# Projections of a GLA and forgetting-attention decoder step: forget gates as one wide block, sample rows in every block, gate blocks moved to the middle

### What is the reference?

```python
# GLA layer: q, k, v, g (and a rank-16 gate z)
proj = h @ w_in
q, k, v, g, z = jnp.split(proj, [DK_TOT, 2 * DK_TOT, 2 * DK_TOT + DV_TOT, 2 * DK_TOT + 2 * DV_TOT], axis=-1)
...
# shared keys, values and forget gates (H_B = 16 columns)
u = rms_norm(x) * (1 + scale) + shift
p = u @ w_kv
k = rms_norm(p[..., :D_B].reshape(B, L, H_B, HD_B)) * k_norm
v = p[..., D_B:2 * D_B].reshape(B, L, H_B, HD_B)
logf = jax.nn.log_sigmoid((p[..., 2 * D_B:] + b_f).astype(jnp.float32))
...
# forgetting attention: query and gate
proj = h @ w_in
q = rms_norm(proj[..., :D_B].reshape(B, L, H_B, HD_B)) * q_norm * (HD_B ** -0.5)
g = proj[..., D_B:]          # enters as silu(g)
```

### What does the change do?

The forget gates of all tokens are projected with the weight as the stationary operand into four units of 512 tokens, turned back by 16 transposes, and passed through one chain of VectorE and ScalarE operations; one transfer stores them. The samples' unit is rows of 512 columns in every block; where the block is turned, four transfers store it element by element into the turned layout. In fox the two gate blocks stand between the two query blocks, and the running sums of the forget gates go with the last block. In kv and fox the first quarter of the input is loaded, modulated and split ahead of the first weight block.

```diff
+        wide_logf = plan[-1].kind == "logf"
+        if wide_logf:
+            p_logf, HB = plan[-1], g.HB
+            W = NT * HB
+            gates_T, ps_gates = aux[0:HB, 0:T], g.bank[5][:, 0:W]
+            x_gates, a_gates = stage[:, 0:W], stage[:, W:2 * W]
+            x_gates_s, a_gates_s = small[0:NS, 0:HB], small[0:NS, HB:2 * HB]
+            gates_kept, gates_turned, gates_chain = sem("gates_kept"), sem("gates_turned"), sem("gates_chain")
+            gates_exp, gates_ln, gates_made, gates_stored = sem("gates_exp"), sem("gates_ln"), sem("gates_made"), sem("gates_stored")
+        full_blocks = n_blocks - wide_logf
...
+        def gates_products(pe, three_passes):
+
+            p, n = p_logf, p_logf.base
+            for G in range(NG):
+                pe.wait_ge(evac_done, UB * n + G + 1)
+                for k in range(K):
+                    if G == 0:
+                        pe.wait_ge(w_ready, K * n + k + 1 + K)
+                    mm = three_passes(g.bank[G][:, :], (w_hi[:, k, 0:P], w_lo[:, k, 0:P]),
+                                      (h_hi[:, k, G * NB:(G + 1) * NB], h_lo[:, k, G * NB:(G + 1) * NB]), k == 0, k == K - 1)
+                mm.then_inc(ps_full, 1)
+            pe.wait_ge(evac_done, UB * n + LINES)
+            for k in range(K):
+                three_passes(g.bank[LINES][:, 0:HB], hs_rows(k), (w_hi[:, k, 0:HB], w_lo[:, k, 0:HB]),
+                             k == 0, k == K - 1).then_inc(w_free, 1)
+            for t in range(NT):
+                if t % R == 0:
+                    pe.wait_ge(gates_kept, t // R + 1)
+                mm = pe.transpose(ps_gates[:, t * HB:(t + 1) * HB], gates_T[:, t * P:(t + 1) * P], g.ident[0:HB, 0:HB])
+            mm.then_inc(gates_turned, 1)
+
+        def gates_values(dve):
+
+            p, n = p_logf, p_logf.base
+            for G in range(NG):
+                dve.wait_ge(ps_full, NT * n + G + 1)
+                dve.tensor_copy(gates_T[:, G * NB:(G + 1) * NB], g.bank[G][0:HB, :]).then_inc(gates_kept, 1)
+            by_tile = lambda a: a.rearrange("p (t h) -> p t h", h=HB)
+            dve.wait_ge(gates_turned, 1)
+            dve.wait_ge(stored[0], 16 * ROUNDS * n + 16)
+            dve.tensor_tensor(by_tile(x_gates), by_tile(ps_gates), p.bias.unsqueeze(1).broadcast_to([P, NT, HB]), ALU.add)\
+               .then_inc(gates_chain, 1)
+            dve.wait_ge(w_free, K * n + K + K)
+            dve.tensor_tensor(x_gates_s, g.bank[LINES][0:NS, 0:HB], p.bias[0:NS, :], ALU.add).then_inc(gates_chain, 1)
+            dve.wait_ge(gates_chain, 2)
+            dve.scalar_tensor_tensor(a_gates, x_gates, -1.0, x_gates, ALU.mult, ALU.max).then_inc(gates_chain, 1)
+            dve.scalar_tensor_tensor(a_gates_s, x_gates_s, -1.0, x_gates_s, ALU.mult, ALU.max).then_inc(gates_chain, 1)
+            dve.wait_ge(gates_ln, 2)
+            dve.scalar_tensor_tensor(g.logf_all[:, 0:W], x_gates, 0.0, a_gates, ALU.min, ALU.subtract).then_inc(gates_made, 1)
+            dve.wait_ge(stored[LINES], 64 * n + 64)
+            dve.scalar_tensor_tensor(stage_s[0:NS, 0:HB], x_gates_s, 0.0, a_gates_s, ALU.min, ALU.subtract).then_inc(gates_made, 1)
+            dve.wait_ge(gates_made, 2)
+            dve.tensor_copy(g.logf_s[0:NS, :], stage_s[0:NS, 0:HB]).then_inc(gates_made, 1)
+
+        def gates_logs(act):
+
+            act.wait_ge(gates_chain, 4)
+            act.activation(a_gates, a_gates, ACT.Exp, scale=-1.0).then_inc(gates_exp, 1)
+            act.activation(a_gates_s, a_gates_s, ACT.Exp, scale=-1.0).then_inc(gates_exp, 1)
+            act.wait_ge(gates_exp, 2)
+            act.activation(a_gates, a_gates, ACT.Ln, bias=g.one[:, :]).then_inc(gates_ln, 1)
+            act.activation(a_gates_s, a_gates_s, ACT.Ln, bias=g.one[0:NS, :]).then_inc(gates_ln, 1)
+
+        def gates_store(sp):
+
+            sp.wait_ge(gates_made, 1)
+            sp.dma_start(p_logf.out.rearrange("(t p) h -> p t h", p=P), g.logf_all[:, 0:W].rearrange("p (t h) -> p t h", h=HB))\
+                .then_inc(gates_stored, 16)
+            sp.wait_ge(gates_made, 3)
+            sp.dma_start(p_logf.out_s, stage_s[0:NS, 0:HB]).then_inc(gates_stored, 16)
...
-                        if sums and p.base == 1:
+                        if sums and p is plan[-1]:
                             sums_store(sp, t)
                     if gate and p.base == g.HA - 1:
                         piece_store(sp, pieces)
                     sp.wait_ge(evac_done, UB * (p.base + j) + UB + LINES)
-                    if p.turned:
-                        c = NB // P * NS
-                        sp.dma_start(p.out_s[:, ds(j * c, c)], stage_s[:, 0:c]).then_inc(stored[LINES], 16)
-                    else:
-                        sp.dma_start(p.out_s[:, ds(j * p.width, p.width)], stage_s[0:NS, 0:p.width])\
-                            .then_inc(stored[LINES], 16)
+                    for m in range(NB // P):
+                        part_s = stage_s[0:NS, m * P:(m + 1) * P]
+                        if p.turned:
+                            dst = p.out_s[:, ds(j * (NB // P * NS) + m * NS, NS)].rearrange("p s -> s p")
+                            sp.dma_start(dst, part_s, allow_slow_non_contiguous=True).then_inc(stored[LINES], 16)
+                        else:
+                            sp.dma_start(p.out_s[:, ds(j * p.width + m * P, P)], part_s).then_inc(stored[LINES], 16)
...
-                    load_w(plan[0], 0)
                     for G in range(NG):
+                        if G == 1:
+                            load_w(plan[0], 0)
                         sp.dma_start(h_lo[:, :, G * NB:(G + 1) * NB].bitcast(F32),
                                      turned_x.rearrange("(k p) t -> p k t", p=P)[:, :, G * NB:(G + 1) * NB])\
                             .then_inc(part_loaded[G], 16)
...
-                    if p.turned:
-                        for m in range(NB // P):
-                            for k in range(K):
-                                w_part = (w_hi[:, k, m * P:(m + 1) * P], w_lo[:, k, m * P:(m + 1) * P])
-                                mm = three_passes(g.bank[LINES][:, m * NS:(m + 1) * NS], w_part,
-                                                  (hs_hi[:, k, 0:NS], hs_lo[:, k, 0:NS]), k == 0, k == K - 1)
-                                if m == NB // P - 1:
-                                    mm.then_inc(w_free, 1)
-                    else:
-                        for k in range(K):
-                            w_part = (w_hi[:, k, 0:p.width], w_lo[:, k, 0:p.width])
-                            three_passes(g.bank[LINES][:, 0:p.width], hs_rows(k), w_part,
-                                         k == 0, k == K - 1).then_inc(w_free, 1)
+                    for k in range(K):
+                        w_part = (w_hi[:, k, 0:p.width], w_lo[:, k, 0:p.width])
+                        three_passes(g.bank[LINES][:, 0:p.width], hs_rows(k), w_part,
+                                     k == 0, k == K - 1).then_inc(w_free, 1)
...
+                if turned_x is not None:
+                    part_high(act, 0)
                 split_high(plan[0], 0)
                 if turned_x is not None:
-                    part_high(act, 0)
                     part_high(act, 1)
...
+                if turned_x is not None:
+                    part_values(dve, 0)
                 split_low(plan[0], 0)
                 if turned_x is not None:
-                    part_values(dve, 0)
                     part_values(dve, 1)
                 if gate:
...
         plan = [group("headnorm", w, 0, 1, g.q_fox[:, 0:NB], g.q_fox_s[:, 0:NB], norm=norm, scale=float(g.HD) ** -0.5),
-                group("headnorm", w, 1, blocks - 1, g.q_fox[:, NB:], g.q_fox_s[:, NB:], norm=norm),
-                group("silu", w, blocks, blocks, g.sg_foxT, g.sg_fox_sT, turned=True)]
+                group("silu", w, blocks, blocks, g.sg_foxT, g.sg_fox_sT, turned=True),
+                group("headnorm", w, 1, blocks - 1, g.q_fox[:, NB:], g.q_fox_s[:, NB:], norm=norm)]
         projection_phase(nc, g, "fox", g.x1, g.x1_s, g.mod_fox, g.mod_fox + g.K, plan,
```

More of the change, by code:

```diff
@@ L277, in projection_phase @@
         p.base, p.chain0, p.help0 = n, chain, helped_n
-        p.chain_per = {"headnorm": 3, "logf": 4}.get(p.kind, 0)
-        p.help_per = {"silu": 1, "headnorm": 2, "logf": 1}.get(p.kind, 0)
+        p.chain_per = {"headnorm": 3}.get(p.kind, 0)
+        p.help_per = {"silu": 1, "headnorm": 2}.get(p.kind, 0)
         n, chain, helped_n = n + p.blocks, chain + p.chain_per * UB * p.blocks, helped_n + p.help_per * UB * p.blocks
@@ L309, in projection_phase @@
         ps_full, evac_done = sem("ps_full"), sem("evac_done")
-        helped, help_chain, dve_chain = sem("act_helped"), sem("act_help_chain"), sem("dve_chain")
+        helped, dve_chain = sem("act_helped"), sem("dve_chain")
         loads_done, loads_fixed = sem("loads_done"), sem("loads_fixed")
@@ L614, in _ @@
                     w2_load(sp)
```

(38 more changed lines are left out.)

### Where does the old version spend its time?

How to read it: one execution, slowest core, us unless ns; L and a number is a source line. 1 busy time by engine, 2 the same in 40 slices (tenths; PEclk the granted TensorE clock), 3 DMA queues, 4 the chain that set the end, 5 groups by cost and what they waited for, 6 DMA issues and landing times. The chain is left out here.

```text
span 3335.7 us, 44733 instructions
## 1 busy us (share of the span) xinstructions
PE 3055.9 (92%) x16452; PEld 2203.0 (66%) x16452; DVE 1544.2 (46%) x3622; ACT 998.0 (30%) x1596; POOL 751.0 (23%) x427
## 2 busy tenths in 40 slices
PE   6589999998899968999969999889999999997799
PEld 2378787886677857888868888744444444443557
DVE  1632223211777638431137621177676767772433
ACT  0411222211555643210262211024433334433100
POOL 1310000000000002000002000247766766767000
PEclk7688989998899989999859998779999999998899
DMA  9521112212576533211032211232133213311774
GB/s 341 169 78 70 51 73 83 73 46 99 166 226 193 163 115 136 73 71 47 29 120 78 75 73 38 84 112 85 39 103 106 87 40 99 103 33 52 269 229 129
DMA packets 265625, 355.09 MB, mean 106 GB/s; under 512 B 24044, under 2 KB 156140, under 8 KB 265377
## 3 DMA queue, kind: packets, MB, share of 16 engines
q1 hardware_dynamic: 263060, 344.10, 31.0%
q0 software_dynamic: 2304, 8.39, 0.7%
q10 hardware_dynamic: 72, 0.07, 0.0%
HBM read 250.15 MB, written 102.10 MB: 106 GB/s over the span
## 5 line engine op out<-in xcount | busy, mean ns | idle before, releaser
L2210 POOL TENSOR_TENSOR at_p_sum<-at_p_sum,at_p 128x1024 f32<-128x1024 f32 (+3 forms) x264 | 541.6, 2052 | 94.5 <-ACT at_p L2066 82.8
L2066 ACT ACTIVATE at_p<-psum 128x1024 f32<-128x1024 f32 (+1 forms) x320 | 286.9, 897 | 512.8 <-PE psum L1906 510.4
L2112 DVE CUSTOM_DVE_ANT_0 psum<-psum,at_f_wide 128x512 f32<-128x512 f32 (+3 forms) x640 | 376.8, 630 | 0.0
L1986 PE MATMUL psum<-at_p,at_v 128*64 128x512 f32 (+3 forms) x1280 | 305.6, 556 | 0.1
L637 PE MATMUL psum<-kv_w_hi,kv_h_hi 128*128 128x512 f32 (+1 forms) x640 | 244.9, 383 | 17.5 <-DVE kv_h_lo L543 17.5
L638 PE MATMUL psum<-kv_w_lo,kv_h_hi 128*128 128x512 f32 (+1 forms) x640 | 244.9, 383 | 0.0
L639 PE MATMUL psum<-kv_w_hi,kv_h_lo 128*128 128x512 f32 (+1 forms) x640 | 244.9, 383 | 0.0
L974 POOL TENSOR_TENSOR kv_hs_lo<-kv_stage,kv_hs_hi 128x64 fp32r<-128x64 f32 x1 | 0.3, 320 | 1068.2 <-ACT kv_hs_hi L725 1068.2
L637 PE MATMUL psum<-gla_w_hi,gla_h_hi 128*128 128x512 f32 x512 | 201.2, 393 | 0.0
L638 PE MATMUL psum<-gla_w_lo,gla_h_hi 128*128 128x512 f32 x512 | 200.1, 391 | 0.0
L639 PE MATMUL psum<-gla_w_hi,gla_h_lo 128*128 128x512 f32 x512 | 199.9, 390 | 0.0
(11 more groups left out here) (442 smaller groups left out, 6527.5 us busy)
## 6 DMA issues: line engine op xcount, KB each, us to landing
mod_w<-in_ada_w SPq DMA_DIRECT2D x12, 2048.0 KB, 17.9
at_f_wide<-F SPq DMA_DIRECT2D x32, 512.0 KB, 5.9
at_page<-in_cache_k SPq DMA_DIRECT2D x32, 512.0 KB, 3.5
gla_w_raw<-in_gla_w_in SPq DMA_DIRECT2D x6, 2048.0 KB, 8.2
mod_w<-in_kv_ada_w SPq DMA_DIRECT2D x4, 2048.0 KB, 10.2
v_gla<-gla_stage SPq DMA_DIRECT2D x32, 256.0 KB, 2.0
sg_gla<-gla_stage SPq DMA_DIRECT2D x32, 256.0 KB, 2.0
gl_sg<-sg_gla SPq DMA_DIRECT2D x16, 512.0 KB, 4.1
```

The lines of the kernel that those rows point to most:

```text
L1986: mm = pe.matmul(bank_o[half[a], skip:NB], v[u][:, i, half[a]], p_tile[e % PT][:, a, skip:NB], start=(i == 0), stop=(i == R * G + R - 1), ...
L2066: act.activation(p_tile[e % PT][:, :, skip:NB], pair_of(bank_st[e % 2])[:, :, skip:NB], ACT.Exp)\
L2112: op = dve.tensor_tensor_reduce(pair_of(at(n))[:, a, 0:w], pair_of(at(n))[:, a, 0:w], f_wide[:, a, c * NB:c * NB + w], 1.0, -3.0e38, ALU.s ...
L2210: pool.tensor_tensor(p_sum[s][:, :, skip:NB], p_sum[s][:, :, skip:NB], p_tile[e % PT][:, :, skip:NB], ALU.add).then_inc(p_added, 1)
```

### What were the times without the change?

| what | value |
|---|---|
| median of 3 runs | 3336.11 us (3332.48 to 3336.53) |
| profiled execution | 3337.32 us |
| its span | 3335.7 us |
| PE busy | 3055.9 us (92%) |
| VectorE busy | 1544.2 us (46%) |
| ScalarE busy | 998.0 us (30%) |
| mean granted TensorE clock | 0.923 |

### What did the forecast say?

TensorE was taken to set the pace in the projections. Turned blocks 47, forget gates 45 and the starts of kv and fox 8, less 4 for element-wise stores, gave 96 us: 3240 us, range 3222 to 3262.

### Did it help?

Change in run time: -3.1%.

The kernel takes 3230.06 us in the median of three runs (3224.74 to 3237.28) against 3336.11 us: a ratio of 0.9687, 95% interval 0.9655 to 0.9719, 106 us faster.

A forecast was written before the change was run, and what follows sets the result against it.

The forecast's parts named there:

- The samples' unit as rows: Turned blocks: rows cost 5.4 us instead of 21.7 (gla) and 18.9 (fox), freeing about 16 us twice and 13 us.
- The end of fox: The gate block that ended fox adds some 2 us of gain, estimated, since a headnorm unit's tail is longer.
- The forget gates: Narrow block of about 1635 to 1722 us replaced by wide products, samples, transposes, one chain and store: about 45 us gained.
- The start: Start of kv and fox: input's part before the 4.9 us weight split, TensorE starts on first slice; 4 us each.
- The element-wise stores: Turned blocks' stores of 1,024 elements each may hold the store queue, despite four store buffers; 4 us taken off.
- The feared case: Sixteen element-wise stores block the queue over 30 us per turned block, TensorE stalls in all four: 3345 us; slower 0.03.

### Why the prediction held, and which terms missed

The forecast was 3240 us, 96 us faster; 3230 us were measured, inside the range.

**The main cause** is that two kinds of narrow matmul left TensorE's path: the forget gates' 408 matmuls of 16 columns, and 96 of 8 columns for the samples in each of four turned blocks. Under them TensorE was hardly idle (busy for 79 of 81 us in the gates), but its granted clock fell to 0.50, 1.2 GHz, and a narrow matmul then took 0.21 us, nearly as long as one of 512 columns at full clock (0.226 us). In the traces the gates gave 54.7 us, the samples 29.8 us in gla and 21.7 us in fox. Two runs confirm both: with only the gates' products put back as narrow ones the kernel took 3283.7 us; with only the samples' narrow units and their stores put back, 3281.6 us.

**In the gates more than half is the clock.** With 256 instead of 16 columns in each of the same prompt matmuls the granted clock stayed at 1.00 and the kernel took 3244.8 us, 39 us less, although each matmul did 16 times the work. The kernel before shows the same within one unit, where a matmul of 8 columns took 0.108 us while the clock was 1.00 and 0.208 us once it was 0.50. The rest goes with their number, 408 instead of 136 with the samples and the transposes. The merged chain of ScalarE and VectorE operations, which removes 32 table loads of 1.28 us, is not the reason: it was in place in the run of 3283.7 us.

A weight load of 128 columns comes with every narrow matmul. By the Trainium skill, "TensorE: Matmul & The Clock Gate", section "LDWEIGHTS (loading the stationary operand)", a load lasts about the number of its columns over 1.2 GHz, which gives an estimate of 107 ns for 128. The narrow pace of 0.108 us at a clock of 1.00 agrees with this, while at 0.50 the pace is 0.208 to 0.213 us. That it is the load which sets this pace is not shown: a load's own record lasts 0.19 us at 1.00 and 0.33 us at 0.50, overlapping the next, and no run changed the loads alone.

**The samples' unit as rows** was forecast to give 16 us at each of two boundaries in gla and 13 us between fox's gate blocks; it gave 14.9 and 13.3. The size held; of the causes named, one did not. The cost of the narrow unit was laid to its matmuls, to the slow clock behind it and to a wait for the next weight, but TensorE was busy for all 27.00 us of a window around the boundary in fox, and its waits have no entry there or at gla's. The 96 matmuls alone took 16.8 us in fox (2024.27 to 2041.09), and the next nine wide ones came 0.44 us apart, instead of 0.226, before the clock was back, 2 us more. In gla the 21.7 us also held a product of the decay gate, which lengthens every fourth unit by 1.3 us (6.71 instead of 5.44) before and after and so was not to be gained.

**The end of fox** was put at some 2 us, and gave 8.4. The mis-sized term is the tail of before: 16.7 us lay between the last prompt unit and the samples' evacuation, as the narrow unit ran there at half clock too (63 matmuls in 13.00 us at 0.50); the headnorm tail of now takes 8.2 us. The forecast gave no row for the 2 us and named only the longer tail of a headnorm unit. Between the two gate blocks the two evacuations had stood 0.33 us apart (2042.54 and 2042.87), as VectorE's weight split, 5.12 us from 2037.51, held up the first; at fox's end no split follows.

**The forget gates** were put at about 45 us and gave 54.7. The wide form was charged 22 us of products, 7 for the samples and the transposes, 7 for the chain of values and 6 for the store; the last three had no row behind them, and all three were too long. Samples and transposes took 3.7 us instead of 7 (1625.6 to 1629.3), the chain 4.3 instead of 7, and the exposed store cost 1.7 us and not 6: from the last gate operation to fox's first fill it is 4.9 us of idle now against 3.3 before.

**The start**, with the input's first quarter ahead of the weight, was put at 4 us each and gave 2.9 in kv and 4.7 in fox. No run put this order back alone. The reason given, that VectorE gets tight, fits the traces: kv's first matmul came 4.3 us earlier, but the first unit's evacuation came no earlier, as VectorE had the same splits to do ahead of it, and TensorE then waited 0.6 us for a buffer. The other 0.8 us of kv was not traced.

**The element-wise stores** were charged 4 us for the store queue, and cost TensorE nothing in the trace. They do hold the queue: 6.2 us for four behind gla's first turned block, and with the weight's load behind them the next block's first store went out 6.6 us after its evacuation (312.04 to 318.66). Four store buffers of 5.4 us, 21.8 in all, cover that. The feared case, over 30 us of a blocked queue per block, did not come. What the order in fox buys was not in the sum at all: with the gate blocks last, the kernel took 3243.9 us, 10 to 14 us more, since the stores' landing, 10.9 us of wait, then stands ahead of the attention. The Trainium skill says in "DMA: Bandwidth & Descriptors", section "Rules for kernel authors", that a non-contiguous last dimension becomes one descriptor per element; the trace agrees, with packets under 512 bytes up by 15,936, from 24,044 to 39,980, where sixteen such transfers, 16,384 elements, came in.

The misses of the end, the gates and the stores add up to 6.4 + 9.7 + 4 = 20 us; less the 1.1 us that each gla boundary gave short, 18 us, which is the distance from the 96 us forecast to the 114 us of the traces' sum. So these misses ran the same way, and the forecast stands closer to the medians' 106 us than to the traces. Why the medians show 8 us less than the sum was not settled; the runs of the kernel after spread over 12.5 us.

### What carries over to other kernels?

Do not cost a narrow matmul by its columns: here one of 8 took 0.108 us and one of 256 took 0.119, both at full clock, and one of 512 took 0.226. Where a product has a narrow side, put it on the stationary operand, so that fewer matmuls stream many columns each, and turn the small result back; and look at the granted clock of the stretch, since a busy TensorE can run at half of it. A store that must turn small rows element by element was free here in the middle of a phase and cost its landing at the end, so the block that needs it should not be the last. Where an estimate leans on the distance between two operations, check that neither was held up by something else in its engine's order, as the evacuation behind the weight split was.

### What was not expected of the hardware?

Sixteen times the columns made each matmul faster: 0.119 us with 256 columns against 0.210 us with 16, with as many weight loads, as the granted clock was 1.00 in one and 0.51 in the other. And 1,024 elements per transfer in four transfers took 17.9 us from the first issue to the next phase's first load, for 16 KB in all.
